# A router whose first job gets a selection of its own, and GpSimd's two low halves set behind that selection

**Profile.** The page is one execution under the profiler, slowest core; times in us unless marked ns, Lnnn a source line. Parts: engine busy times, 40 slices in busy tenths (PEclk is TensorE's granted clock), DMA queues, the critical chain, the costliest instruction groups (busy, mean ns, idle before and its releaser), DMA issues.

```text
span 2264.2 us, 34694 instructions
## 1 busy us (share of the span) xinstructions
PE 2234.3 (99%) x12090; PEld 1933.7 (85%) x12090; DVE 1605.6 (71%) x1915; ACT 1208.8 (53%) x1235; POOL 252.7 (11%) x108
## 2 busy tenths in 40 slices
PE   9999999999999999999999999999999999999997
PEld 8999788888888888888888888888887888888886
DVE  2999876555566554544587665567558899999997
ACT  4445555444444444344554454454447778787885
POOL 4898201000000000000100000000010000101000
PEclk9999999999999999999999999999999999999999
DMA  7666366666666665555567666665566999999995
GB/s 204 196 171 183 117 201 167 186 187 190 192 189 186 185 188 192 195 188 200 169 190 210 175 184 187 185 186 189 197 227 252 386 371 369 376 374 391 374 378 227
DMA packets 446262, 515.97 MB, mean 228 GB/s; under 512 B 12911, under 2 KB 407831, under 8 KB 410263
## 3 DMA queue, kind: packets, MB, share of 16 engines
q1 hardware_dynamic: 443268, 502.21, 68.0%
q0 software_dynamic: 2656, 12.70, 1.4%
q10 hardware_dynamic: 272, 0.20, 0.0%
HBM read 513.40 MB, written 6.29 MB: 230 GB/s over the span
## 4 chain that ended last, share of the span: by engine, by line
PE 90%; DVE 4%; issue 2%; ACT 2%; POOL 1%; DVEq 0%; ACTq 0%; POOLq 0%
PE ps L2448 25%; PE ps L2333 16%; PE ps L2453 13%; PE ps L2665 10%; PE ps L2682 7%; PE ps L2670 5%; PE ps L2522 2%; PE ps L2235 2%; PE ps L2236 2%; PE ps L2255 2%; DVE ps L1385 1%; ACT whi L729 1%; PE ps L2346 1%; POOL wlo L557 1%; PE ps L2176 1%
## 5 line engine op out<-in xcount | busy, mean ns | idle before, releaser
L729 ACT ACTIVATE whi<-raw 128x2048 fp32r<-128x2048 f32 x286 | 547.4, 1914 | 355.6 <-PE ps L2333 183.3
L1305 DVE TENSOR_TENSOR wlo<-raw,whi 128x2048 fp32r<-128x2048 f32 x247 | 565.4, 2289 | 205.3 <-ACT whi L729 205.3
L2448 PE MATMUL ps<-xT,whi 128*128 128x512 f32 x2528 | 604.8, 391 | 1.1 <-ACT whi L729 1.1
L2448 PEld LDWEIGHTS ps<-xT,whi 128*128 128x128 f32 x2528 | 464.1, 188 | 90.8 <-ACT whi L729 1.3
L2453 PEld LDWEIGHTS ps<-xT,wlo 128*128 128x128 f32 x2528 | 325.1, 191 | 13.0 <-DVE wlo L1305 0.2
L2453 PE MATMUL ps<-xT,wlo 128*128 128x256 f32 x2528 | 329.2, 283 | 0.0
L993 ACT ACTIVATE wk<-ps 128x256 f32<-128x256 f32 x184 | 68.8, 383 | 442.7 <-PE ps L2453 442.3
L2333 PE MATMUL ps<-whi,act 128*128 128x512 f32 x1088 | 257.8, 389 | 0.0
L2333 PEld LDWEIGHTS ps<-whi,act 128*128 128x128 f32 x1088 | 204.2, 188 | 42.6 <-ACT act L911 0.3
L1311 DVE TENSOR_TENSOR wlo<-raw,whi 128x2048 fp32r<-128x2048 f32 x94 | 214.0, 2286 | 3.8 <-ACT whi L739 3.3
L739 ACT ACTIVATE whi<-raw 128x2048 fp32r<-128x2048 f32 x88 | 168.1, 1914 | 32.7 <-PE ps L2665 22.0
(11 more groups left out here) (344 smaller groups left out, 2780.0 us busy)
## 6 DMA issues: line engine op xcount, KB each, us to landing
raw<-in_w_in SPq DMA_DIRECT2D x72, 1024.0 KB, 5.5
raw<-in_w_exp_up SPq DMA_DIRECT2D x56, 1024.0 KB, 7.5
raw<-in_ffn_w_gate SPq DMA_DIRECT2D x44, 1024.0 KB, 5.6
raw<-in_ffn_w_up SPq DMA_DIRECT2D x44, 1024.0 KB, 5.6
raw<-in_ffn_w_down SPq DMA_DIRECT2D x44, 1024.0 KB, 4.7
raw<-in_w_exp_gate SPq DMA_DIRECT2D x40, 1024.0 KB, 6.7
raw<-in_conv_w_in SPq DMA_DIRECT2D x32, 1024.0 KB, 6.1
more_raw<-in_w_exp_down SPq DMA_DIRECT2D x32, 1024.0 KB, 7.8
```

What stands on the lines that cost most here:

```text
L729: fn(whi[:, s % 2, :], raw[:, s % RING, :], ACT.Copy).then_inc(hi_ready, 1)
L1305: V.tensor_tensor(wlo[:, s % 2, :], raw[:, s % RING, :], whi[:, s % 2, :], ALU.subtract).then_inc(lo_ready, 1)
L2448: mm(out_at, whi[:, s % 2, at:at + P], moving, start=(k == 0), stop=False)
```

**Starting point.**

- median of 3 runs: 2266.95 us (2265.92 to 2267.31)
- the profiled execution: 2265.97 us, its span 2264.2 us
- mean granted clock of PE: 0.997 of full
- busy over the span: PE 2234.3 us (99%), DVE 1605.6 (71%), ACT 1208.8 (53%), POOL 252.7 (11%)
- HBM: 513.40 MB read, 6.29 MB written

**Task.**

```python
def hierarchical_moe(x, w_rg, b_rg, w_re, b_re, w_gate, w_up, w_down):
    t = x.reshape(-1, d); tf = t.astype(jnp.float32)
    p_group = jax.nn.softmax(tf @ w_rg + b_rg, axis=-1)
    pg, g_idx = lax.top_k(p_group, 1)
    oh_g = jax.nn.one_hot(g_idx[:, 0], N_GROUPS)
    exp_logits = (tf @ w_re + b_re).reshape(-1, N_GROUPS, EXPERTS_PER_GROUP)
    sel_logits = jnp.einsum('tg,tge->te', oh_g, exp_logits)
    pe, e_idx = lax.top_k(jax.nn.softmax(sel_logits, axis=-1), TOP_K_INNER)
    ...
    hid = jax.nn.silu(jnp.einsum('td,edf->tef', t, w_gate)) * jnp.einsum('td,edf->tef', t, w_up)
    y = jnp.einsum('tef,efd->td', hid * gate[:, :, None], w_down)
def second_block(...):
    ...
    h = h + (g_conv * y_conv + g_sgu * y_sgu) @ w_out[l]
    h = h + hierarchical_moe(rms_norm_2(h, norm_ffn_g[l]), ...)
    return rms_norm_2(h, norm_final_g)
```

**Modification.** Five things change together. (1) PE transposes chunk c - 1 of tile 1 inside the row stage, behind chunk c of tile 0; ACT's stream is rewritten: the high parts of tile 0 follow its root, the copies out of PSUM alternate with the squares, and the high parts of tile 1 and then those of expert panels 0 and 1 stand last. The last copy out of PSUM goes to DVE. (2) The int32-to-f32 casts of `iota` and of the token numbers go ahead of the row adds. (3) For job 0 DVE compares the group-0 logit with the maximum, PE makes the ranks with three bf16 products instead of five fp32 ones, and one multiplication gives the slots; the one-hot choice of all groups and the ranks of all groups (`group_choice`, `group_ranks`, PE's `ranks`) come later, among the expert panels. (4) Two runs of idle products of PE (`fill`) shrink from 6 + 6 to 2 + 4. (5) POOL waits for `sel_ready` before each of its two low halves, and DVE passes their counts on later.

```diff
@@ POOL
-            pool.affine_select(out=wsT[:, 0, :], in_=wsT[:, 0, :], compare_op=ALU.is_gt, fill=0.0, base=0,
+            pool.affine_select(out=wsT[:, 0, :], in_=wsT[:, 0, :], compare_op=ALU.is_ge, fill=0.0, base=0,
                                pattern=[[1, P]], channel_multiplier=-1).then_inc(tri_ready, 1)
+            pool.memset(ones_b, 1.0).then_inc(bf_ready, 1)
+            pool.wait_ge(tri_ready, 1)
+            pool.tensor_copy(tri_b, wsT[:, 0, :]).then_inc(bf_ready, 1)
...
             for s in range(2):
                 pool.wait_ge(add_done, 16 + NC * (s + 1))
                 pool.dma_start(h_rows[s * P:(s + 1) * P, :], h[:, s, :]).then_inc(rows_saved, 16)
+                pool.wait_ge(sel_ready, TOK)
                 pool.wait_ge(hi_ready, MOE + s + 1)
                 pool.tensor_tensor(wlo[:, s, :], raw[:, s, :], whi[:, s, :], ALU.subtract).then_inc(lo_pool, 1)
@@ ACT
-            for c in range(NC):
-                row_square(1, c)
-                if c == 0:
-                    row_root(0)
-                    hi(MOE, 0)
-                    hi(MOE, 1)
-                if c == NC - 1:
-                    row_root(1)
-                a.wait_ge(tt_turned, NC + c + 1)
-                fn(tiles[:, 4 * c:4 * c + 4, P:2 * P], ps[:, 4 + c, :].rearrange("p (k c) -> p k c", c=P), ACT.Copy).then_inc(tt_ready, 1)
...
+            row_square(1, 0)
+            row_root(0)
+            token_hi(0)
+            late_evacuation(0)
+            row_square(1, 1)
+            late_evacuation(1)
+            row_square(1, 2)
+            late_evacuation(2)
+            row_square(1, 3)
+            row_root(1)
+            token_hi(1)
+            hi(MOE, 0)
+            hi(MOE, 1)
...
-            for q in range(NC):
-                token_hi(q)
             raw_row(0, FIRST_ROWS[0])
@@ DVE
+            v.wait_ge(tri_ready, 3)
+            own.mark(V.tensor_copy(iota, iota.bitcast(I32)))
+            own.mark(V.tensor_copy(st[:, INFO + 1:INFO + 4:2], sti[:, 3:3 + TOK]))
             for c in range(NC):
                 row_add(0, c)
...
-            pool_lo(2 * KT + 5)
+            v.wait_ge(late_turned, NC)
+            V.tensor_copy(tiles[:, 12:16, P:2 * P], ps[:, 7, :].rearrange("p (k c) -> p k c", c=P)).then_inc(tt_last, 1)
             row_sum(1)
             row_scale(1)
...
+            for q in range(NC):
+                token_lo(0, q)
...
             step(V.reduce_max(mx, lg[:, :, 0:GROUPS], AX_X))
-            V.tensor_tensor(dg, lg[:, :, 0:GROUPS], bc(mx, 4), ALU.subtract).then_inc(r_shift, 1)
-            v.wait_ge(r_shift, 1)
-            first_max(ohg, dg)
-            v.sem_inc(r_mask, 1)
-            token_lo(1)
...
+            V.tensor_tensor(mask_b[:, 0:TOK], lg[:, :, 0], mx, ALU.is_equal).then_inc(first_mask, 1)
+            token_lo(1, 0)
+            v.wait_ge(first_rank, 1)
+            step(V.tensor_tensor(slot[:, :, 0], ps[:, 2, 0:TOK], mask_b[:, 0:TOK], ALU.mult))
             select(0)
...
             v.wait_ge(gain_in, 96)
-            token_lo(2)
+            token_lo(1, 1)
             slot_info(0)
+            token_lo(1, 2)
             scaled_row(0, 0)
-            token_lo(3)
+            token_lo(1, 3)
             scaled_row(0, 1)
             gathered_lo(0, 0, FIRST_TURN[0])
+            pool_lo(2 * KT + 5)
             scaled_row(0, 2)
             gathered_lo(0, 1, FIRST_TURN[1])
+            pool_lo(2 * KT + 6)
             scaled_row(0, 3)
...
             expert_lo(MOE, 2)
+            group_choice()
             chosen_logits()
...
             expert_lo(MOE, 8)
+            group_ranks()
             overflow()
@@ PE
             def first_rows(c):
                 turn_tokens(0, c)
+                if c >= 1:
+                    turn_tokens(1, c - 1)
                 if c >= 2:
                     logits(0, c - 2)
...
-            fill(6)
-
-            pe.wait_ge(tri_ready, 1)
-            pe.wait_ge(r_mask, 1)
...
+            fill(2)
+
+            pe.wait_ge(bf_ready, 2)
+            pe.wait_ge(first_mask, 1)
+            mm(ps[:, 2, 0:1], tri_b, mask_b[:, 0:1], start=True, stop=True)
+            mm(ps[:, 2, 1:2], ones_b, mask_b[:, 0:1], start=True, stop=False)
+            mm(ps[:, 2, 1:2], tri_b, mask_b[:, 1:2], start=False, stop=True).then_inc(first_rank, 1)
+            fill(4)
...
             in_panel(MOE, 5, 1, 1)
+            ranks()
             slots()
```

More of the change, by code:

```diff
@@ L341, in build_program @@
         tt_first = sem("tt_first")
+        late_turned = sem("late_turned")
+        tt_last = sem("tt_last")
+        first_mask = sem("first_mask")
+        first_rank = sem("first_rank")
+        bf_ready = sem("bf_ready")
         tt_ready = sem("tt_ready")
@@ L1905, in _, with group_choice, group_ranks @@
             step(V.reduce_max(mx, lg[:, :, 0:GROUPS], AX_X))
-            V.tensor_tensor(dg, lg[:, :, 0:GROUPS], bc(mx, 4), ALU.subtract).then_inc(r_shift, 1)
-            v.wait_ge(r_shift, 1)
-            first_max(ohg, dg)
-            v.sem_inc(r_mask, 1)
-            token_lo(1)
[L1912 to L1918, removed]
-            step(V.tensor_tensor(low, inlow, rank, ALU.mult))
-            step(V.tensor_tensor(slot[:, :, 0:GROUPS], ohg, bc(low, GROUPS), ALU.mult))
-            select(0)
+            V.tensor_tensor(mask_b[:, 0:TOK], lg[:, :, 0], mx, ALU.is_equal).then_inc(first_mask, 1)
+            token_lo(1, 0)
+            v.wait_ge(first_rank, 1)
+            step(V.tensor_tensor(slot[:, :, 0], ps[:, 2, 0:TOK], mask_b[:, 0:TOK], ALU.mult))
+            select(0)
+            def group_choice():
+                V.tensor_tensor(dg, lg[:, :, 0:GROUPS], bc(mx, 4), ALU.subtract).then_inc(r_shift, 1)
+                v.wait_ge(r_shift, 1)
+                first_max(ohg, dg)
+                V.tensor_copy(mask_b[:, 4:4 + 2 * GROUPS].rearrange("p (t c) -> p t c", t=TOK), ohg).then_inc(r_mask, 1)
+            def group_ranks():
+                v.wait_ge(rank_done, 1)
+                rk = ps[:, 2, 0:8].rearrange("p (t c) -> p t c", t=TOK)
+                step(V.tensor_scalar(ovf, ps[:, 2, 8:12], float(P), None, ALU.is_gt))
+                step(V.tensor_tensor(eq, ohg, rk, ALU.mult))
+                step(V.reduce_sum(rank, eq, AX_X))
+                step(V.tensor_scalar(inlow, rank, float(P), None, ALU.is_le))
+                step(V.tensor_tensor(low, inlow, rank, ALU.mult))
+                step(V.tensor_tensor(slot[:, :, 0:GROUPS], ohg, bc(low, GROUPS), ALU.mult))
             def overflow():
@@ L2584, in turn_tokens @@
                     i = tr(ps[:, t * NC + c, k * P:(k + 1) * P], h[:, t, (4 * c + k) * P:(4 * c + k + 1) * P], ident[:, :])
-                i.then_inc(tt_turned, 1)
+                i.then_inc(late_turned if t else tt_turned, 1)
             def logits(t, c):
-                pe.wait_ge(tt_ready if t else tt_first, c + 1)
+                if t == 1 and c == NC - 1:
+                    pe.wait_ge(tt_last, 1)
+                else:
+                    pe.wait_ge(tt_ready if t else tt_first, c + 1)
                 if t == 0 and c == 0:
@@ L2615, in _, with ranks @@
             i.then_inc(logits_done, 1)
-            fill(6)
-            pe.wait_ge(tri_ready, 1)
-            pe.wait_ge(r_mask, 1)
-            ohg = wk[:, OHG:OHG + 8]
-            tri = wsT[:, 0, :]
-            mm(ps[:, 2, 0:4], tri, ohg[:, 0:4], start=True, stop=True)
-            mm(ps[:, 2, 4:8], ones[:, :], ohg[:, 0:4], start=True, stop=False)
-            mm(ps[:, 2, 4:8], tri, ohg[:, 4:8], start=False, stop=True)
-            mm(ps[:, 2, 8:12], ones[:, :], ohg[:, 0:4], start=True, stop=False)
-            mm(ps[:, 2, 8:12], ones[:, :], ohg[:, 4:8], start=False, stop=True).then_inc(rank_done, 1)
-            fill(6)
+            fill(2)
[5 more added lines that the diff above has]
+            fill(4)
+            def ranks():
+                pe.wait_ge(r_mask, 1)
+                b0, b1 = mask_b[:, 4:8], mask_b[:, 8:12]
+                mm(ps[:, 2, 0:4], tri_b, b0, start=True, stop=True)
+                mm(ps[:, 2, 4:8], ones_b, b0, start=True, stop=False)
+                mm(ps[:, 2, 4:8], tri_b, b1, start=False, stop=True)
+                mm(ps[:, 2, 8:12], ones_b, b0, start=True, stop=False)
+                mm(ps[:, 2, 8:12], ones_b, b1, start=False, stop=True).then_inc(rank_done, 1)
             gates = wk[:, GATE:GATE + 8]
@@ L2638, in gather @@
             def gather(q, bank):
-                pe.wait_ge(tlo_ready, TOK * (q + 1))
+                pe.wait_ge(tlo_ready, NC + q + 1)
                 if q == 0:
```

31 lines of the change are left out of this document (14 added, 17 removed).

**Outcome.** Run time stayed within half a per cent, up by 0.19%.

| | before | after |
|---|---|---|
| median, 17 runs each on one chip | 2267.32 us (2265.92 to 2268.63) | 2272.07 us (2271.25 to 2272.55) |
| span of the profiled execution | 2264.2 us | 2269.9 us |
| ratio of the times | | 1.0019, 95% interval 1.0013 to 1.0026 |

The change makes the kernel slower by 4.75 us where +3 was forecast. That is just past the 0.2% (4.5 us) that was set as the limit of no change, and the interval has values on both sides of it; that it is not zero is clear. The time lies inside the range of 2266.5 to 2274.0, at the upper end of what the forecast's own terms span (2268 to 2272).

What follows compares the result with a forecast made beforehand. PE, full behind panel 9, passes on any change in when it reaches that panel (about 1738 us). Terms -0.2 - 0.6 + 1.3 + 2.4 = +2.9, say +3, gave a 2270.0 us median; range 2266.5 to 2274.0.

Steps and rivals of the forecast that it cites:

- The store behind the selection: POOL's second store, queued behind low half 0, issued at 1693.75 instead of 1685.21 and landing 4.9 us later, delays `raw_row(0)`.
- t0: Instant when ACT copies the first gathered row chunk, `raw_row(0)`; forecast at 1699.05 against 1699.25 us, 0.2 earlier.
- DVE's small steps: Six small instructions behind the low half of panel 2 and six behind panel 8's, 0.2 us each: +2.4 us.
- the prediction's list of signs: Expected observations in the profile, among them PE's waits for panel 4's and panel 9's low halves each about 1.2 us longer.
- the token low part that left it: Between the first two scaled rows DVE does one token low part instead of two: -0.6 us up to the first expert panel.
- the half clock: PE, idle 8.5 us before the first scaled row, starts the ramp at 1.2 GHz: +1.3 us, between 0 and 3.
- The selection: In the router, the `Sel` pair done at 1689.2 instead of 1696.5 us: 7.3 us earlier.
- a pair behind 1691: Sign in the router: a `Sel` pair later than 1691 us makes the prediction wrong on the slow side.
- I put the logits at 1687.2: Term for when PE finishes the router's logits, near 1687.7 before: some 0.5 us of waiting for ACT's last copy goes.
- the clock falls inside the logits: Rival: half clock on the last three logit groups delays the selection and everything behind by 2.4 us; +5.3, 2272.3; chance 0.14.
- DVE's token part: A token low part reading two SBUF tensors starts as POOL is released and slows POOL's low half: 0.3 us added.
- the rival with 8.6: Rival: POOL's second store lands 8.6 us after issue, as before; t0 at 1702.8, +6.6, 2273.6 us; chance 0.16.

Runs made afterwards that it cites:

- no_sel_wait: The changed kernel with POOL's wait for the selection (`sel_ready`) before its low halves removed; 2270.75 us, ratio 1.0013.
- clock_kept: The changed kernel with 26 idle fp32 products of PE added behind gather 1, before the first scaled row; 2273.19 us, ratio 1.0023.
- before_dve_lows: The kernel before with the low halves of panels 0 and 1 made by DVE in its idle time, POOL only storing; 2264.86 us, ratio 0.999.
- stores_first: The changed kernel with POOL's loop split, both stores of `h_rows` issued before the first wait for `sel_ready`; 2271.62 us, ratio 1.0018.

**Why the prediction was right, and where its sizes were off.**

**The mechanism held.** The store behind the selection bound t0 (its DMA ends ACT's idle time), PE idled 7.59 us (some 8 were expected; 6.16 and 5.66 in the other two profiles) and started the ramp at half the clock, and DVE's small steps lengthened PE's waits, panel 9's from 0.38 to 1.50 us. The other new wait, 1.14 us, is for panel 3's low half and not, as the prediction's list of signs has it, for panel 4's, which stayed at 1.58: the steps stand between the low halves of panels 2 and 3. From t0 to panel 9 it took 38.8 us in each of the three profiles of before and 41.9, 41.7 and 42.3 in those of after: +3.2 by the mean, where +3.1 was forecast (-0.6 + 1.3 + 2.4). Of it, t0 to the first expert panel gave 6.42 - 5.55 = +0.9 (forecast +0.7) and the small steps the rest, 2.3 (forecast 2.4). The two terms inside the +0.9 can be told apart: at the full clock the stretch took 4.9 us (no_sel_wait, clock_kept), so the token low part that left it gave 5.55 - 4.9 = 0.65 (forecast 0.6) and the half clock cost 6.42 - 4.9 = 1.5 (forecast 1.3).

**The selection came less early.** The forecast had 7.3 us; against the profile on which it was made it is 25.06 - 19.92 = 5.1, against the mean 5.8. The `Sel` pair started at 1692.13 (1690.96 with the late start of 1.17 us taken off), and the prediction had named a pair behind 1691 as a sign of being wrong on the slow side. The term that failed is "I put the logits at 1687.2": DVE scaled them at 1690.65, or 1689.5 with the late start taken off. The order alone did what was said of it. The forty records began at 1684.31, and at the full clock they would, by the prediction's own estimate of 4.05 us, have been over at 1688.36, which is 1687.2 with the late start taken off. But the clock fell while they ran, and the idle products behind them began only at 1690.33. That was the rival called "the clock falls inside the logits". It happened in all three profiles of after, and at 1690.33 - 1688.36 = 2.0 us (2.2 and 1.6 in the other two) it cost most of the 2.4 that it was given. The small rest, 0.3 us, lies between the logits and the pair.

Whether the new order makes the clock fall earlier isn't settled. Over the fourteen profiles the granted clock goes to half between 1685.0 and 1688.3 us, in the three of before at 1687.8 to 1688.3, in those of after at 1686.4 to 1687.5. Counted from the first `row_add` that is 16.8 to 17.2 us against 14.6 to 15.2, so the two kernels don't overlap. But before_dve_lows, with before's order on PE, has it at 1685.2, 14 us behind the first `row_add` (forty records in 6.89 us). So the earlier fall goes with the kernel, and that PE's new order is its cause isn't shown.

**The store, in two sizes.** POOL's low half took 4.91 us, 0.4 longer than the 4.51 of the next one; 0.3 had been added for DVE's token part, which had started 0.18 us before it. The landing took 4.1 to 4.2 us in the three profiles, where 4.9 had been taken and 8.6 kept as the end: a megabyte had been beside the old store, and the rival with 8.6 falls. The Trainium skill (DMA: Bandwidth & Descriptors, Anatomy of one DMA - SWDGE (gpsimd) path) has a fit of 2.0 us plus a byte count over 436,000, an estimate of 4.4 us for this megabyte; the trace agrees within 0.2, and it would have been the nearer value. Together -0.6 us against the forecast, which hid a part of the late selection. From profile to profile, t0 came 29.62 - 28.28 = 1.34 us later, forecast -0.2. By the means it is only +0.35, because the profile from which the prediction was made has its t0 0.9 us earlier than the mean of the three.

**What was missing.** Two things. One is the 1.15 us at the kernel's start: the prediction took all that the change does not touch to be equal. The other didn't alter the number but the reading: the store was named as what holds the row chain, and in truth POOL's two low halves behind the selection hold DVE just as long, so moving the store alone gives nothing (stores_first). The prediction had the shared access in view for one instruction of 0.6 us on DVE's side and not for the scaled row behind it.

**By the account:** forecast -0.2 + 3.1 = +2.9. Measured +0.35 (t0) + 3.2 (ramp) + 1.15 (start) = +4.7, beside 4.75 in the medians. That this lies no further from +3 is partly luck: the shorter store and the quick first profile took 1.5 us off what the clock in the logits and the kernel's start had added.

**What to carry to other kernels.**

When a wait is put in front of one instruction, walk the rest of that engine's queue: the DMA behind it is late by the wait and the instruction, and whoever waits for the DMA pays. If two engines exclude each other on SBUF, delaying one of them moves the collision to the next instructions with two SBUF inputs; here it went away when the work was given to the engine that had idle time, 4.5 us of DVE's for 9 of POOL's. And small steps taken out of one path go where the engine truly rests, which is where its timeline shows an idle time that no other engine's long instruction covers. Last, before two medians are compared, compare the time at which both kernels reach the first place that the edit touches.

**What the runs showed that I had not expected.**

- A DVE instruction of 2 elements per partition waited 2.91 us for POOL, one of 8 elements 4.59: the size of the instruction did not matter.
- The `Sel` pair, which has one 128x128 tensor as its input and the other operand as a column, was held too, 4.60 us instead of 0.48. The copy `st<-ps` out of PSUM ran in 0.16 us at 1694.16 in the profile after, in the middle of POOL's low half, between two token parts of which the second was held.
- Three profiles of one kernel put the end of the ramp at 67.1, 67.9 and 69.0 us; what differs between them is when PE's clock was at half. A term of 1 us read off one profile of such a stretch is no better than that.
- 85 idle products at the kernel's start take 10.3 to 11.8 us depending on the build, at the full clock, and the difference is still there when the first `row_add` starts, at 1670.8 to 1671.1 us in before and 1671.9 to 1672.3 in after.
